# Four small shifts of order and place between an expert layer and a gated attention layer

## The edit

The tile `fin` is allocated ahead of the arena instead of behind it. GpSimd's squares no longer wait for `gained0`. ScalarE's third decay runs ahead of the eviction of the third `gla_qk1` bank. In the last unit the early projections come after pairs 2, 4 and 6 instead of 0, 2 and 4.

```diff
+        fin = sb("fin", [128, 3, KT])
         AW = 31900
         arena = sb("arena", [128, AW])
-        fin = sb("fin", [128, 3, KT])
...
-            def squares_fin(t, adds, gains):
+            def squares_fin(t, adds):
...
                 pool.wait_ge(added, adds)
-                pool.wait_ge(gained0, gains)
...
-            squares_fin(0, 6, 8)
-            squares_fin(1, 8, 16)
+            squares_fin(0, 6)
+            squares_fin(1, 8)
...
-            decay(0)
-            decay(1)
+            for n in range(3):
+                decay(n)
             copy(gk[:, 2:4, :], halves(full("gla_qk1", 2), DK)).then_inc(freed[ACT_], 1)
-            decay(2)
             keep_v(0)
...
-                elif u == UNITS - 1 and p == 0:
+                elif u == UNITS - 1 and p == 2:
                     pe.wait_ge(gained0, 8)
                     lead("gla_lr", begin("gla_lr"), slot("glalr", 0), 16, 0, 0)
-                elif u == UNITS - 1 and p in (2, 4):
-                    b = begin("gla_qk0") if p == 2 else bank[GROUP0["gla_qk0"] % 4]
-                    lead("gla_qk0", b, slot("glaqk", 0), DK, p // 2 - 1, 0)
+                elif u == UNITS - 1 and p in (4, 6):
+                    b = begin("gla_qk0") if p == 4 else bank[GROUP0["gla_qk0"] % 4]
+                    lead("gla_qk0", b, slot("glaqk", 0), DK, p // 2 - 2, 0)
```

## The program it belongs to

```python
def peer_ffn(h, w_q, sub_keys, expert_u, expert_v):
    ...
        idx = jnp.take_along_axis(cand_i, fin_pos, axis=-1)
        gates = jax.nn.softmax(fin_s, axis=-1)
        u = expert_u[idx]
        act = jax.nn.gelu(jnp.einsum('thkd,td->thk', u, hb).astype(jnp.float32), approximate=False)
        wts = (gates * act).astype(hb.dtype)
        return jnp.einsum('thk,thkd->td', wts, expert_v[idx])
...
        x = x + peer_ffn(h2, w_q[l], sub_keys[l], expert_u[l], expert_v[l])
    return rmsnorm(x, g_final)
...
            q, k, v, g, lr, mq = split_cols(xn @ gla_w_in[i], GLA_SIZES)
            log_a = jax.nn.log_sigmoid((lr @ gla_w_gate_up[i] + gla_b_gate[i]).astype(jnp.float32)) / GLA_GATE_NORM
```

## Where the time went without the edit

| | before |
|---|---|
| median of 3 runs | 1698.68 us |
| lowest and highest run | 1685.97 and 1700.96 us |
| the profiled execution: its time and its span | 1700.96 and 1699.2 us |
| TensorE (PE) busy | 1540.8 us, 91% |
| VectorE (DVE) busy | 905.0 us, 53% |
| ScalarE (ACT) busy | 407.4 us, 24% |
| GpSimd (POOL) busy | 529.9 us, 31% |
| PE, PEclk, DMA, GB/s in 850 to 866 us | 13.88 us, 1.00, 1.01, 426 |
| PE, PEclk, DMA, GB/s in 866 to 900 us | 31.27 us, 0.95, 0.58, 208 |
| PE, PEclk, DMA, GB/s in 900 to 927 us | 26.32 us, 1.00, 0.42, 150 |

### One profiled run, no edit

One profiled execution on the slowest core, in us unless ns is written; L12 is line 12 of the kernel. 1 busy time (PEld: TensorE's weight loads), 2 busy tenths in 40 slices (PEclk: granted clock), 3 DMA queues, 4 the chain that ended last, 5 costly groups with the idle time before them and its releaser, 6 DMA issues. The chain is left out here.

```text
span 1699.2 us, 20961 instructions
## 1 busy us (share of the span) xinstructions
PE 1540.8 (91%) x7248; PEld 1136.3 (67%) x7250; DVE 905.0 (53%) x2281; ACT 407.4 (24%) x986; POOL 529.9 (31%) x472
## 2 busy tenths in 40 slices
PE   7999989999777777777799999999999999899998
PEld 6887865555222323222357788999999878799997
DVE  2502455676767766676554733555552235555555
ACT  1110122222222222222124421111122235211112
POOL 2000133334334444444332103445530000345542
PEclk9999999999999999999999999999997999999999
DMA  7448399999999999999964136344443310344441
GB/s 265 149 153 183 127 389 410 426 427 411 427 427 426 428 426 427 427 424 408 426 280 153 50 129 238 139 159 148 152 148 122 124 50 1 149 150 149 160 174 62
DMA packets 56880, 421.58 MB, mean 248 GB/s; under 512 B 6560, under 2 KB 7008, under 8 KB 10752
## 3 DMA queue, kind: packets, MB, share of 16 engines
q0 software_dynamic: 38944, 277.19, 40.2%
q1 hardware_dynamic: 17856, 143.39, 23.0%
HBM read 416.12 MB, written 3.45 MB: 247 GB/s over the span
## 5 line engine op out<-in xcount | busy, mean ns | idle before, releaser
L1789 PE MATMUL wide<-arena 128*128 128x512 f32 x1024 | 473.8, 609 | 115.3 <-ACT arena L562 114.8
L1789 PEld LDWEIGHTS wide<-arena 128*128 128x128 f32 x1024 | 188.9, 192 | 385.7 <-issue 194.8
L1172 DVE CUSTOM_DVE_ANT_0 arena<-arena,wide 128x1024 f32<-128x1024 f32 x256 | 312.5, 1221 | 195.7 <-DMA arena<-uv_dram,arena 193.4
L444 POOL DMA_INDIRECT arena<-uv_dram,arena x256 | 259.0, 1012 | 415.8 <-PE wide L1789 290.3
L1597 PE MATMUL bank<-hT,wring 128*128 128x256 f32 (+1 forms) x960 | 211.5, 381 | 3.4 <-DVE hT L1020 2.5
L562 ACT ACTIVATE arena<-arena 128x2 f32<-128x2 f32 (+4 forms) x197 | 67.2, 343 | 559.9 <-DVE arena L1172 433.4
L1597 PEld LDWEIGHTS bank<-hT,wring 128*128 128x128 f32 (+1 forms) x960 | 176.5, 185 | 35.8 <-DVE hT L1020 3.3
L1362 DVE SCALAR_TENSOR_TENSOR arena<-arena,prm 128x255 f32<-128x255 f32 (+1 forms) x152 | 131.1, 883 | 56.0 <-ACT arena L562 55.5
L2009 PE MATMUL wide<-arena,wring 128*128 128x256 f32 x704 | 158.6, 379 | 0.0
L2009 PEld LDWEIGHTS wide<-arena,wring 128*128 128x128 f32 x704 | 130.9, 190 | 16.2
L455 POOL TENSOR_TENSOR arena<-arena 128x512 f32<-128x512 f32 x18 | 23.8, 1322 | 355.3 <-ACT arena L562 354.6
(11 more groups left out here) (238 smaller groups left out, 1776.0 us busy)
## 6 DMA issues: line engine op xcount, KB each, us to landing
wring<-ffn_dram SPq DMA_DIRECT2D x44, 1536.0 KB, 6.6
wring<-win_dram SPq DMA_DIRECT2D x16, 1024.0 KB, 5.1
wring<-wout_dram SPq DMA_DIRECT2D x8, 1024.0 KB, 13.9
wring<-wout_dram SPq DMA_DIRECT2D x4, 1280.0 KB, 5.7
wring<-mix_dram SPq DMA_DIRECT2D x4, 1024.0 KB, 4.8
wring<-wqd_dram SPq DMA_DIRECT2D x4, 1024.0 KB, 10.3
arena<-uv_dram,arena POOLq DMA_INDIRECT x256
wring<-memkv_dram SPq DMA_DIRECT2D x4, 1024.0 KB, 9.2
```

The lines of the kernel that those rows point to most:

```text
L444: pool.indirect_dma_start(out=G[:, n % NBUF, :], out_offset=None, in_=a["uv"], in_offset=bass.IndirectOffsetOnAxis(ap=idx[:, u, r:r + 1], ...
L1172: V.tensor_tensor_reduce(out=G[:, n % NBUF, 0:D], in0=G[:, n % NBUF, 0:D], in1=wide[:, 0:2, :].rearrange("p a b -> p (a b)"), scale=1.0, s ...
L1789: ins = MM(wide[:, 2 + h, :], diag[:, n % 4, e, :], G[:, r % NBUF, D + 512 * h:D + 512 * (h + 1)], start=r % (HEADS * TOPK) == 0, stop=r % ...
```

## Forecast, written ahead of the run

Transfers bound the kernel up to the last gathered row, TensorE from 874.42 us. 1698.7 + 1.9 + 1.1 = 1701.7 us; as some of the second term may be absorbed, it said 1701.0 us, range 1688 to 1708.

## Measured

New time over old: 1.0077, so slower.

The changed kernel is slower, by less than one per cent. Over 20 runs of each it takes 1705.64 us (1697.47 to 1708.88) against 1692.21 us (1683.0 to 1701.66) before: a ratio of 1.0077 with a 95% interval of 1.0057 to 1.0095, so about 13 us: 1705.64 - 1692.21 = 13.4.

A forecast was written before the change was run, and what follows sets the result against it.

The forecast's parts named there:

- The two costs that it counted: Moved early projections between the last two pairs, plus 1.9 us; third decay before the last key bank's copy, about 1.15 us.
- Two steps that it priced at 0: The small tile's move, shifting the arena by 96 bytes, and GpSimd's squares starting about 1 us earlier: each 0.
- The 96 byte shift: Moving the small tile shifts the arena by 96 bytes; priced at 0 in the sum.
- the strongest way to a slower kernel: Shifted arena slows each of 256 gathered rows by 3% of 2.44 us: 19 us, some 1720 us; over 1% slower: 0.09.
- the rows set the pace: Up to the last gathered row transfers bound the kernel; VectorE waits for them about every 2.44 us.
- GpSimd's earlier squares: Squares may start about 1 us earlier, but VectorE released the copy that waits for them: worth 0.
- The projection between the last two pairs: A 1.91 us group leaves the slack after pair 2; the like lands where TensorE has no slack: plus 1.9 us.
- The third decay ahead of the eviction of the last key bank: ScalarE idles 0.97 us there, the decay takes 2.13 us; copy and first score matmuls come about 1.15 us later.

The follow-up runs named there:

- the first experiments: Against 25 runs of before: only the small tile moved, ratio 1.0063; the changed kernel with the tile put back, 1.0037; the arena 128 bytes later, 1.0058.

## Looking back

### Why the prediction was right in its range, and wrong about the tile and GpSimd's squares

The main cause of the loss is the one line that looks harmless: the 96 byte tile `fin` moved ahead of the arena. With that line alone changed in the kernel before, it took 1700.66 us against 1689.91, a ratio of 1.0063 (1.0039 to 1.0087), while the whole change came to 1.0077 (1.0057 to 1.0095). The forecast was 1701 us, 2.3 us more than before, and the measured 1705.64 us lies inside its range of 1688 to 1708; the measured change, 13.4 us, is almost six times the 2.3. The two costs that it counted, both of order, were there: the projections moved later in the last unit, and the third decay ahead of an eviction. Two steps that it priced at 0 were wrong, and one of them is most of the result.

That the number came so close is luck. The time before that it started from, 1698.68 us, is the median of three runs; the median of twenty is 1692.21, so it started 6.5 us too high. The two terms that it left at 0 cost 8.7 + 2.2 = 10.9 us, and more than half of that is hidden by the high start: from 1692.21 us the same 2.3 us would have given 1694.5, 11 us short.

**The 96 byte shift, priced at 0: about 9 us.** The built program puts the arena of before at byte 100,864 of each partition, which is 394 x 256. The gather buffers in it start 32,768 bytes (four tensors of 8 x 256 floats) and 16,384 bytes (scores, 16 x 256 floats) further on, 192 x 256 in all, and each is 8,192 bytes long; so all 8 start at multiples of 256. With the arena 32, 96 or 128 bytes later the gathers moved 419 to 422 GB/s instead of 427 where they alone fill the DMA engines; with it 256 bytes later, at 395 x 256, they moved 426 to 428, and the kernel took 1689.03 us against 1691.09 (ratio 0.9988, 0.9955 to 1.0022). From the start of VectorE's first reduction of a gathered row to that of the last, in one profiled execution of each, the three kernels with the buffers on a multiple of 256 (the one before, the one with only the order changed, the one with the 256 byte shift) took 657.0, 656.2 and 653.5 us, 655.6 in the mean. The five others (the changed one, the tile alone moved, 128 bytes, the changed one with GpSimd's wait put back, 32 bytes) took 662.4, 664.8, 664.0, 665.1 and 665.0, 664.3 in the mean. That is 8.7 us over 256 rows, 0.034 us a row, 1.4% of 2.44. The prediction had slower rows as the strongest way to a slower kernel, but as 3% of each row, 19 us, and left them out of the sum without a reason; the direction was right and the size about half. That the rows set the pace, so that each delay of a row is paid in full, was read correctly (of the two times that it subtracted for a row, 871.98 and 874.42, the second is TensorE's; VectorE's next reduction starts at 874.43): the tile alone cost 10.8 us between the medians, 9.2 us of it between the first and the last reduction (664.8 against 655.6).

The Trainium skill's "DMA: Bandwidth & Descriptors", section "How a descriptor splits into AXI transactions", states that a descriptor is cut into transactions of 256 bytes, and that the first transaction of one that does not start on a 256 byte boundary begins at the boundary below. The Trainium skill tells this there of what a transaction reads; here it is the target in SBUF that moved. Applied to a row of 8 KB it would make 33 pieces instead of 32, about 3% more by an estimate from that page of the Trainium skill. The dependence on 256 agrees with the runs here, the measured loss is 1.4%, and it is nearly the same at 32, 96 and 128 bytes. Which part of the path loses it, no run shows.

All this is measured on gathers. The ring of plain weight loads starts at byte 16,512, 128 bytes beyond a multiple of 256, in every one of these kernels, and the median time of its 8 KB packets in the traces is 309 ns. That of the gathers' packets is 309 ns on a multiple of 256 and 312 to 313 off it. So the loss may belong to gathers alone; no run moved the ring.

**GpSimd's earlier squares, priced at 0: 2.2 us.** The prediction asked only who waits for the squares. It did not ask what VectorE does while they run. Without the wait the square starts 0.05 us after the first of VectorE's last four gains (its products of the residual with the norms' weights, for the first projections), both read `xT`, and the four gains take 3.08 us instead of 0.87. The first of them alone takes 2.02 us, where 0.28 is usual, and ends within 0.1 us of the square; TensorE waits 2.11 us for it. In the changed kernel with GpSimd's wait put back alone the gains took 0.87 us again, and the stretch from the end of the last pair of rows to the first key projection 13.60 us instead of 15.76. The Trainium skill's "SBUF — State Buffer", section "Who interferes with whom", states that VectorE in a two-port mode and GpSimd contend for a pair of ports, and that the one that issues first holds it for its whole instruction while the other stands still. A first gain of 2.02 us next to a square of 1.89 us agrees with a wait for one whole instruction; but by the starts in the trace VectorE was 0.05 us ahead, and waited all the same. That the square's overlap costs the time is shown; that the ports are the reason is not.

**The projection between the last two pairs, priced at 1.9 us: 1.7.** From the last reduction to the copy of the sum it took 6.40 us instead of 4.68. The 1.91 us group starts at 882.17, 1.02 us after the start of the last reduction, and the last pair starts at 883.91, 1.74 us behind it.

**The third decay ahead of the eviction of the last key bank, priced at 1.15 us (in the sum 1.1): 1.3.** TensorE's wait ahead of the first scores grew from 0.68 to 1.96 us. Nothing came back within the stretch read: 33 us after the first scores, at the third value projection, TensorE is still 7.7 us behind the timeline of before (959.91 against 952.20), as it was at the first scores (926.16 against 918.46).

The three costs of order make 1.7 + 2.2 + 1.3 = 5.2 us. The kernel with only the 128 byte shift took 39.86 us from the last reduction to the first scores (883.06 to 922.92), the one with only the order changed 45.05 us (876.40 to 921.45), both at full clock: 5.2 us again. With the 8.7 us of the gathers the sum is 13.9, and 20 runs of each kernel gave 1705.64 - 1692.21 = 13.4 us. The costs of the projection and of the decay are read from these timelines; no run changed either of them alone.

### What to carry to other kernels

Where a stage is bound by gathers, as here, the address of their target is part of the tuning: a small tile allocated ahead of a large one moves every buffer behind it. So start gather buffers at a multiple of 256 bytes, by padding what stands ahead of them or putting it behind, and look at the GB/s of the stage after any change of the allocation. A wait that looks superfluous may be keeping two engines apart; before it is dropped, look at what the other engines do at the time at which the released instruction will then run. Work moved "between" two pieces is free only where the row shows idle time behind the first: one place later, it stood in the chain.

### What the runs showed of the hardware

TensorE's granted clock falls from 1.00 (2.4 GHz) to 0.50 (1.2 GHz) for short stretches, and not in the same places in every execution. In the profiled execution of before it was 0.81 and 0.77 right as the key projections began:

```profile
893.00:897.00 4.00, 3.09 (x10) 0.81 0.94 338
897.00:901.00 4.00, 4.00 (x16) 0.77 0.80 207
```

There, 96 matmuls of the key projections took 22.62 us, and 20.93 in the profiled execution of after, at full clock. That is 1.7 us that neither the order nor the place gave. Around 1300 us, where TensorE had been busy without a gap (20.00 of 20 us), the clock was 0.50 in the execution of before and 1.00 in that of after.

Much of the spread between runs of one kernel goes with this clock. Of the 25 runs of before that the first experiments are measured against, the nine with a mean granted clock of 0.990 or more have a median of 1685.63 us, and the seven at 0.984 or less one of 1697.28 us. What makes the clock fall in one execution and not in another, no run shows.
